# Keeping the residual transposed, with host layouts, a query norm folded into the exponential, and a router in row groups

## The chip, the cores and the metric

The kernel runs on one core of one Trainium2 chip. The metric is the device time of one execution in microseconds (us). Engines: PE is TensorE (matmuls; PEld its weight loads), DVE is VectorE, ACT is ScalarE, POOL is GpSimd, SP is the engine whose queue issues nearly all transfers. All data is float32.

## The reference, cut to what matters

One decoder layer on 256 tokens of width 1024:

```
p = rms_norm(h, norm_mix_g) @ w_in               # split: q, kc, vc, ks, vs, kw, vw, gates, r, k, v, loras
h = h + concat(nsa_mixer(p), rwkv7_mixer(p)) @ w_out
# cross-attention into 256 memory tokens, 4 heads of 256
q = rms_norm((rms_norm(h, norm_x_g) @ xq_w).reshape(.., 4, 256), xq_g)
k = rms_norm((rms_norm(mem, norm_mem_g) @ xk_w).reshape(.., 4, 256), xk_g);  v = memn @ xv_w
h = h + softmax(q k^T / 16) v @ xo_w
# mixture of experts, top 4 of 32, each 1024 -> 2048 -> clamped SwiGLU -> 1024
x2 = rms_norm(h, norm_ffn_g);  logits = x2 @ router_w + router_b
h = h + sum over the top 4 of softmax(top logits) * mlp_e(x2)
```

## The kernel before

The program is written engine by engine. Each engine runs its own list of instructions in order and waits on counting semaphores. Matmul results go to eight banks of PSUM; seven of them go round, and a tile may be written when the owner's `freed` semaphore has been reached. A weight tile is 1024x256, 1 MB; `JOBS` lists the tiles in order, three slots in SBUF hold them, and SP's queue loads job j when the last matmul of job j-3 is done (`job_in`, L1920).

The **front**. x is loaded by token rows (`h`, 128 tokens on the partitions, two halves). ACT squares it with a row sum, DVE scales the rows, PE transposes them (`turn_norm`, L334), DVE multiplies the gain in while it takes them from PSUM (`turned`, L1027), and `hnT` holds the normed input with features on the partitions. The gain itself comes as rows and is transposed, as are all small vectors (`vrows`, L1973 to L1988, many small transfers). Then follow projections of 16 matmuls each (`project`, L345): the loras, k, r, v of the RWKV part, the compression input, two jobs that give keys by features and values by tokens (`keys_job`, L411), two query jobs, and 24 gate columns (L446). Memory is normed and transposed in the same way as x after the first projection.

The **middle**. An order written out by hand (`core` and `fill`, L260 to L289) interleaves the RWKV chunks (a blocked triangular inverse, L535), the sparse attention, and the key and value projections of the memory (`xk_step`, `xv_step`). `xkn_step` (L1230 on DVE) norms the keys of a cross-attention head; `cmp_step` (L1128 on DVE) makes the input of the compression product (L471 on PE). The RWKV output of each row half ends in `yvar_step` (L1218).

**Behind it** four output jobs (L778 to L786) multiply with tokens on the output partitions (`rows_job`, L670); DVE adds to `h` by rows (L1302), PE transposes (`turn_block`, L763), DVE multiplies the next gain in (L1306). The token norm's root is got by rows, turned into a row by a diagonal matrix and a sum by ones (L798), and multiplied into the query projections (L1325). `CROSS` (L291) orders cross-attention: projection of a head, norm of its query (sum over squares by PE L666/L667, root by ACT, two DVE products L1331), scores (L806), transposes of the probabilities (L814), product with the values (L823). The exponential of ACT takes a constant scale 1/16 and a bias from the row maximum. Then four more output jobs (`xo_w`), the same residual, and the router (L833): for each token half and each of the eight k-steps a matmul with 32 moving columns. DVE chooses the top four (L1363 to L1390), PE counts places (L860 to L864), and `gather` (L868) fills 64 slots of an expert by a selection matrix.

The **experts**. A ring of six pieces of 2 MB holds one expert (12.6 MB); SP refills a piece when PE has used it (`item`, L2029); the first refill is issued when `half_used` shows that half of expert 0's first piece is used. Six pieces of expert 0 are loaded among the late front jobs (L2018 to L2023), and four pairs of 1 MB tiles of later experts ahead of time (`piece_ahead`, L2006) into buffers that become free. The last 2 MB piece of all comes in three parts (L2059 to L2061).

Of the kernel before, what the change touches and what calls it, by code (L numbers as in the profile page):

```python
# [12 lines left out]
P = 128  # L13
# [7 lines left out]
T = 256  # L21
TT = T // P
# [32 lines left out]
        ("w_in", C_KC), ("w_in", C_KS), ("w_in", C_KW), ("q", 0), ("q", 1), ("gl", C_GL),  # L55
# [5 lines left out]
J_LORA, J_K, J_R, J_V, J_KC, J_KS, J_KW, J_Q, J_GL, J_CMP, J_XK, J_XV, J_OUT, J_XQ, J_XO = \  # L61
    0, 1, 3, 5, 7, 8, 9, 10, 12, 17, 13, 18, 22, 26, 30
# [9 lines left out]
NV = sum(r for _, r in VROWS)  # L72

# [16 lines left out]
def build(nc, a, out):  # L90

    ctx = ExitStack()
    with ctx:
# [7 lines left out]
        def sb(name, *dims, dt=F32, rows=P):  # L101
# [4 lines left out]
        h = sb("h", TT, D)  # L106
        hnT = sb("hnT", KD, T)
        hn = sb("hn", 2048)
        wsl = sb("wsl", WSLOTS * 2048)
# [9 lines left out]
        vecs = sb("vecs", P)  # L119
        omka = sb("omka", 4)  # L120
        eps_col = sb("eps_col", 2)
        rw = sb("rw", KD, NE)
        rb = sb("rb", 3 * NE)
        rbb = sb("rbb", NE)
        psq = sb("psq", TT, 4)
# [8 lines left out]
        early = sb("early", 3680)  # L134
        masks4, masks3, identc = view(early, 0, 4, CH), view(early, 256, 3, CH), view(early, 448, CH)
        dist, mreset, vrows, perow = view(early, 512, T), view(early, 768, T), view(early, 1024, P), view(early, 1152, 2, P)
        blk, blk64, o256 = (view(early, 1408 + P * i, P) for i in range(3))
        sc_c, ptc, xsq, xrs = view(early, 1792, TT, 8, 16), view(early, 2048, 2, 2, P), view(early, 2560, 2, T), \
            view(early, 3072, T)
        distc, maskc, peT = view(early, 3328, TT, 16), view(early, 3360, TT, 16), view(early, 3392, 2, CMP // 2)  # L140
        cw2, gates, wend, vcmp = view(early, 3424, HD), view(early, 3488, TT, 24), view(early, 3536, 4, 4), \
            view(early, 3552, 2, HD)
        junk = xrs
# [31 lines left out]
        ksT, kwT = view(hn, 1024, T), view(hn, 1280, T)  # L175
        vs, vw = view(hn, 1536, TT, P), view(hn, 1792, TT, P)
# [6 lines left out]
        memx = view(qx, 0, TT, D)  # L183
# [7 lines left out]
        rsB = view(hn, 1024, T)  # L191
        diag = view(hn, 1280, TT, P)
        xs = view(hn, 0, 2, MEM)
        xpt = view(hn, 512, 2, 2, P)

        hf = hnT[:, :, :].rearrange("p a b -> p (a b)")
# [31 lines left out]
        def wjob(j, n=256):  # L228
            return slot(j)[:, 0:8 * n].rearrange("p (k n) -> p k n", k=8)
# [55 lines left out]
        for i, step in enumerate(core):  # L285
            order.append(step)
            if i >= start:
# [3 lines left out]
        CROSS = [("project", 0), ("project", 1), ("norm", 0), ("project", 2), ("norm", 1), ("score", 0), ("score", 1),  # L291
                 ("project", 3), ("norm", 2), ("turn", 0), ("turn", 1), ("norm", 3)]
        for n in range(0, 2 * X_H, 2):
            if n:
                CROSS += [("turn", n), ("turn", n + 1)]
            if n + 2 < 2 * X_H:
                CROSS += [("score", n + 2), ("score", n + 3)]
            CROSS += [("pv", n), ("pv", n + 1)]
# [11 lines left out]

        NORMS = ["x", "mem"]

        @block.tensor
        def _(pe):
# [14 lines left out]
            def loaded(j):  # L329
                transfers = sum({"q": 4, "cmp": 2, "w_out": 3}.get(JOBS[i][0], 1)  # L330
                                for i in range(j % WSLOTS, j + 1, WSLOTS))
                pe.wait_ge(sem(f"weights_in_{j % WSLOTS}"), 16 * transfers)

            def turn_norm(which, src, freed):  # L334

                for tt in range(TT):
                    pe.wait_ge(sem("rows_normed"), 2 * NORMS.index(which) + tt + 1)
                    for half in range(2):
                        t = tile("turn", which, tt, half, freed=(freed, 2 * tt + half + 1))
                        for k in range(4):  # L340
                            c = (4 * half + k) * P
                            mm = pe.transpose(t[:, k * P:(k + 1) * P], src[:, tt, c:c + P], ident[:, :])
                        mm.then_inc(sem("tile_ready"), 1)
# [9 lines left out]
            pe.wait_ge(sem("ident_set"), 1)  # L353

            pe.wait_ge(sem("gain_in"), 16)
            t = tile("gain", freed=("gain", 1))
            pe.transpose(t[:, 0:8], vrows[0:8, :], ident[0:8, 0:8]).then_inc(sem("tile_ready"), 1)
            hn3 = view(hn, 0, TT, D)
            turn_norm("x", hn3, "xT")
            def rwkv_job(j):  # L360
                loaded(j)
                t = tile("job", j, freed=("job_taken", j + 1))
                project(t, wjob(j), hnT).then_inc(sem("tile_ready"), 1)

            pe.wait_ge(sem("xT"), 4)
            pe.wait_ge(sem("consts"), 1)
            for j in range(J_LORA, J_R + 2):
                rwkv_job(j)
                if j == J_LORA:

                    pe.wait_ge(sem("rows_in"), 16 * (len(VROWS) - 1) + 16 * 6)
                    t = tile("vecs", freed=("vecs", 1))
                    pe.transpose(t[:, 0:NV], vrows[0:NV, :], ident[0:NV, 0:NV])
                    for kind in range(2):
                        mm = pe.transpose(t[:, P + CMP // 2 * kind:P + CMP // 2 * (kind + 1)],
                                          perow[0:CMP // 2, kind, :], ident[0:CMP // 2, 0:CMP // 2])
# [1729 lines left out]
```

## Time and profile before

| | |
|---|---|
| median of the runs | 1353.94 us (1353.77 to 1357.16, 3 runs) |
| profiled execution | 1355.13 us, span 1353.4 us |
| PE busy | 1260.2 us (93%) |
| DVE, ACT, POOL busy | 351.1, 193.0, 43.1 us |
| from memory | 440.72 MB, 326 GB/s over the span |
| granted PE clock, mean | 0.980 of 2.4 GHz |

Times in rows are us from the span's start. A line Lnnn is a line of the kernel; one that belongs to a helper (L349, L677, L1018, L1515) carries the instructions of all its callers, so tile names tell them apart. A float32 matmul stands as two records.

### The profile page before, as it was taken

The numbers are of one execution on the slowest core, as the hardware profiler recorded it, in microseconds if no ns is written. First come the engines' busy times: TensorE is split into PE (matmuls) and PEld (weight loads), VectorE is DVE, ScalarE is ACT, GpSimd is POOL, SyncE is SP. The second block draws the span as 40 slices with busy tenths as digits, with TensorE's granted clock in tenths as the row PEclk, the third lists the DMA queues.
The fourth block names the chain that finished last, engine by engine and source line by source line (L and its number), as shares of the span: only waits on it lengthen the run. The fifth ranks groups of instructions, "written<-read, shape, count | busy, mean of one in ns | idle before, by whom it ended". The sixth has DMA issues, their size and how long they took to land.

```text
span 1353.4 us, 19305 instructions
## 1 busy us (share of the span) xinstructions
PE 1260.2 (93%) x7814; PEld 650.8 (48%) x7814; DVE 351.1 (26%) x843; ACT 193.0 (14%) x460; POOL 43.1 (3%) x98
## 2 busy tenths in 40 slices
PE   7999888879998999999989999999998999989897
PEld 6888777757777343332324334333333332323322
DVE  3364742232123621211112111111121111212111
ACT  3242234411131000000000000000000000000000
POOL 7100000200000000000000000000000000000000
PEclk9999988999998999999999999999999999999999
DMA  7354211118715899999999999999999999999996
GB/s 240 125 109 138 70 64 32 33 33 322 292 64 240 343 427 429 427 429 428 429 428 428 428 415 428 427 429 430 427 429 430 428 428 429 429 427 430 429 427 284
DMA packets 76563, 442.56 MB, mean 327 GB/s; under 512 B 18800, under 2 KB 49630, under 8 KB 51294
## 3 DMA queue, kind: packets, MB, share of 16 engines
q1 hardware_dynamic: 76350, 441.26, 79.8%
q8 instruction: 41, 0.67, 0.2%
q0 software_dynamic: 160, 0.52, 0.1%
q14 instruction: 12, 0.10, 0.0%
HBM read 440.72 MB, written 1.05 MB: 326 GB/s over the span
## 4 chain that ended last, share of the span: by engine, by line
PE 59%; DMA 34%; DVE 4%; ACT 1%; issue 1%; POOL 0%; SPq 0%; DVEq 0%; ACTq 0%
DMA sb_ring<-in_mlp_w 34%; PE ps L904 19%; PE ps L349 9%; PE ps L963 7%; PE ps L677 6%; PE ps L872 2%; PE ps L548 2%; PE ps L881 2%; PE ps L920 1%; PE ps L940 1%; PE ps L710 1%; PE ps L400 1%; PE ps L418 1%; DVE sb_qx L1018 1%; ACT sb_ring L1515 1%
## 5 line engine op out<-in xcount | busy, mean ns | idle before, releaser
L904 PE MATMUL ps<-sb_ring,sb_hnT 128*64 128x512 f32 x1984 | 445.4, 597 | 34.9 <-DMA sb_ring<-in_mlp_w 33.8
L904 PEld LDWEIGHTS ps<-sb_ring,sb_hnT 128*64 128x64 f32 x1984 | 134.8, 137 | 321.3 <-issue 253.5
L963 PE MATMUL ps<-sb_ring,sb_hnT 128*64 128x512 f32 x1024 | 228.5, 596 | 1.3 <-DMA sb_ring<-in_mlp_w 1.3
L1474 DVE TENSOR_SCALAR sb_early<-ps 128x256 f32<-128x256 f32 x64 | 27.2, 425 | 645.5 <-PE ps L904 645.4
L963 PEld LDWEIGHTS ps<-sb_ring,sb_hnT 128*64 128x64 f32 x1024 | 71.7, 137 | 134.6 <-issue 132.8
L1515 ACT ACTIVATE sb_early<-sb_early 128x256 f32<-128x256 f32 (+2 forms) x72 | 29.4, 409 | 526.5 <-DVE sb_early L1474 516.0
L349 PE MATMUL ps<-sb_hnT,sb_wsl 128*128 128x256 f32 x448 | 98.7, 380 | 1.9 <-DVE sb_hnT L1032 1.0
L349 PEld LDWEIGHTS ps<-sb_hnT,sb_wsl 128*128 128x128 f32 x448 | 84.9, 190 | 14.1 <-DVE sb_hnT L1032 1.2
L1515 ACT ACTIVATE sb_early<-ps 128x512 f32<-128x512 f32 (+4 forms) x44 | 23.0, 525 | 292.0 <-PE ps L963 269.1
L872 PE MATMUL ps<-sb_early,sb_h 128*128 128x128 f32 x512 | 61.8, 281 | 1.6 <-DVE sb_early L1354 1.6
L881 PE MATMUL ps<-sb_early 64*128 64x512 f32 x248 | 61.6, 615 | 0.0
L872 PEld LDWEIGHTS ps<-sb_early,sb_h 128*128 128x128 f32 x512 | 60.3, 197 | 1.8 <-DVE sb_early L1354 1.8
L1515 ACT ACTIVATE sb_hnT<-ps 128x256 f32<-128x256 f32 (+1 forms) x80 | 31.8, 397 | 47.4 <-PE ps L940 44.8
L1448 DVE TENSOR_TENSOR sb_hnT<-ps,sb_vecs 128x512 f32<-128x512 f32 x32 | 20.6, 686 | 68.7 <-PE ps L872 68.7
L940 PEld LDWEIGHTS ps<-sb_ident,sb_hnT 128*128 128x128 f32 x128 | 12.9, 141 | 50.6 <-issue 26.0
L920 PE MATMUL ps<-sb_hn,sb_hot 32*64 32x512 f32 x256 | 34.8, 613 | 1.4 <-DVE sb_hnT L1448 1.4
L677 PE MATMUL ps<-sb_wsl,sb_ox 128*128 128x256 f32 x128 | 31.2, 406 | 0.0
L881 PEld LDWEIGHTS ps<-sb_early 64*128 64x128 f32 x248 | 21.4, 186 | 19.8 <-issue 19.8
L677 PE MATMUL ps<-sb_wsl,sb_mixT 128*128 128x256 f32 x128 | 29.0, 385 | 1.4 <-DVE sb_mixT L1228 1.4
L548 PE MATMUL ps<-sb_ring 64*64 64x64 f32 x768 | 27.6, 233 | 1.8 <-DVE sb_ring L1171 1.3
L677 PE MATMUL ps<-sb_wsl,sb_qx 128*128 128x256 f32 x128 | 28.6, 381 | 0.5 <-ACT sb_qx L1515 0.5
L349 PE MATMUL ps<-sb_ox,sb_wsl 128*128 128x256 f32 x128 | 28.4, 380 | 0.0
(349 smaller groups left out, 980.9 us busy)
## 6 DMA issues: line engine op xcount, KB each, us to landing
sb_ring<-in_mlp_w SPq DMA_DIRECT2D x186, 2048.0 KB, 21.9
sb_wsl<-in_w_in SPq DMA_DIRECT2D x10, 1024.0 KB, 5.9
sb_wsl<-in_xk_w SPq DMA_DIRECT2D x4, 1024.0 KB, 4.9
sb_wsl<-in_xv_w SPq DMA_DIRECT2D x4, 1024.0 KB, 5.0
sb_wsl<-in_xq_w SPq DMA_DIRECT2D x4, 1024.0 KB, 9.7
sb_wsl<-in_xo_w SPq DMA_DIRECT2D x4, 1024.0 KB, 5.0
sb_wsl<-in_mlp_w SPq DMA_DIRECT2D x3, 1024.0 KB, 7.1
sb_ring<-in_mlp_w SPq DMA_DIRECT2D x3, 1024.0 KB, 7.1
```

The lines of the kernel that those rows point to most:

```text
L349: mm = pe.matmul(t[:, g * T:(g + 1) * T], w[:, k, g * P:(g + 1) * P], act[:, k, :], start=k == 0, stop=k == KD - 1)
L548: mm = pe.matmul(t[r, n * CH:(n + 1) * CH], BUF[lhs][r, m, :], moving, start=True, stop=True)
L677: mm = pe.matmul(t[:, tt * T:(tt + 1) * T], lhs(k, tt), w[:, k, :], start=k == 0, stop=k == KD - 1)
L872: mm = pe.matmul(psum[:, 4 + k // 4, k % 4 * PAIR:(k % 4 + 1) * PAIR], h[:, tt, k * P:(k + 1) * P], sel[:, tt, :], start=tt == 0, stop=tt ...
L881: mm = pe.matmul(psum[:, 2 * tt + o2, :], selgT[par][r, tt, :], yb[r, :], start=False, stop=False, skip_group_check=True)
L904: mm = pe.matmul(psum[64 * half:64 * half + 64, 4 + n, :], xgT[:, k, SLOTS * par:SLOTS * par + SLOTS], w[:, at + 512 * half:at + 512 * hal ...
L920: pe.matmul(psum[64 * half:64 * half + 64, 4 + n, :], hot[r, :], bias1[r, :], start=True, stop=False)
L940: mm = pe.transpose(psum[:, 6, m * P:(m + 1) * P], actv[:, m * P:(m + 1) * P], ident[:, :])
L963: mm = pe.matmul(psum[64 * o2:64 * o2 + 64, 7, :], actT[:, 2 * n + m, 64 * q:64 * q + 64], ring[:, at + 512 * o2:at + 512 * o2 + 512], sta ...
L1448: dve.tensor_tensor(xgT[:, 4 * n:4 * n + 4, :], view(psum[:, 4 + n, :], 0, 4, PAIR), bcast(g, P, 4, PAIR), ALU.mult).then_inc(sem("slots_i ...
L1474: dve.tensor_scalar(gl, psum[:, 4 + n, 0:256], 7.0, None, ALU.min).then_inc(sem("glu"), 1)
L1515: return act.activation(o, x, func, **kw)
```

## The change

Host: x and memory arrive transposed (features on partitions), all small vectors as one table `smalls`, each front weight tile as 128 contiguous rows of 8 KB (`w_front`), values and gates as one tile of 280 columns (`w_values`). The residual is kept as `hT`, features on partitions, to the end of cross-attention; only then PE transposes it to rows for the gather. RMS sums over features become sums on PE by a matrix of ones. The first projection takes the input before its norm; the root is multiplied in behind it. The query norm and the token norm of cross-attention become a scale per row of the exponential; the query gain is multiplied into the keys once. The router has 32 output rows and 256 moving columns, with four k-steps in four row groups that are summed with a turn back to token rows. GpSimd adds up squares. The last piece comes in two parts. The other parts of the diff rename buffers and counters accordingly.

```diff
-        ("w_in", C_KC), ("w_in", C_KS), ("w_in", C_KW), ("q", 0), ("q", 1), ("gl", C_GL),
+        ("w_in", C_KC), ("values", 0), ("keys", 0), ("q", 0), ("q", 1),
...
+            t = tile("job", J_LORA, freed=("lora_taken", 1))
+            w = wjob(J_LORA)
+            for half in range(2):
+                pe.wait_ge(sem("x_gained"), half + 1)
+                pe.wait_ge(sem("first_in") if half == 0 else sem("weights_in_0"), 16)
+                for g in range(2):
+                    for k in range(4 * half, 4 * half + 4):
+                        mm = pe.matmul(t[:, g * T:(g + 1) * T], w[:, k, g * P:(g + 1) * P], xg[:, k, :],
+                                       start=k == 0 and g == 0, stop=k == KD - 1, skip_group_check=True)
...
+            pe.wait_ge(sem("norm_summed"), 1)
+            t = tile("xss", freed=("rms_ready", 1))
+            pe.matmul(t[:, 0:T], ones[:, :], xss[:, 0, :], start=True, stop=True).then_inc(sem("tile_ready"), 1)
+            pe.wait_ge(sem("normed"), 2)
...
+                    for k in range(KD):
+                        mm = pe.matmul(t[:, 0:VALUES], hnT[:, k, tt * P:(tt + 1) * P], w[:, k, :],
+                                       start=k == 0, stop=k == KD - 1)
...
+            pe.wait_ge(sem("on"), 2)
+            wout = []
+            for j in range(2):
+                loaded(J_OUT + j)
+                wout.append(tile("wout", j, freed=("h_added", j + 1)))
+                wout_half(j, range(4), wout[j])
+            pe.wait_ge(sem("rwkv_out"), 2)
+            for j in range(2):
+                wout_half(j, range(4, KD), wout[j]).then_inc(sem("tile_ready"), 1)
...
+                        if j == 0 and g == 0 and k % 2 == 0:
+                            pe.wait_ge(sem("hn_scaled"), k // 2 + 1)
...
+            def xqnorm(i):
+                pe.wait_ge(sem("qx_squares"), i + 1)
+                t = tile("xqn", i, freed=("qx_scale", 2 * i + 1))
+                for tt in range(TT):
+                    mm = pe.matmul(t[:, NE * tt:NE * tt + NE], xsq[:, 0, tt * P:(tt + 1) * P], ones[:, 0:NE],
+                                   start=True, stop=True)
...
+                for k in (2 * j, 2 * j + 1):
+                    r = slice(NE * (k % 4), NE * (k % 4) + NE)
+                    mm = pe.matmul(logits[r, 0:T], rw[:, k, :], hnT[:, k, :], start=k < 4, stop=k >= 4,
+                                   skip_group_check=True)
...
+        CROSS = [("project", 0), ("project", 1), ("norm", 0), ("score", 0), ("score", 1), ("project", 2), ("norm", 1),
+                 ("score", 2), ("score", 3), ("turn", 0), ("turn", 1), ("pv", 0), ("pv", 1), ("project", 3), ("norm", 2),
+                 ("score", 4), ("score", 5), ("turn", 2), ("turn", 3), ("norm", 3), ("pv", 2), ("pv", 3),
+                 ("score", 6), ("score", 7), ("turn", 4), ("turn", 5), ("pv", 4), ("pv", 5),
+                 ("turn", 6), ("turn", 7), ("pv", 6), ("pv", 7)]
...
+                if j == 3:
+                    kx = kxT[:, :, :].rearrange("p (j c) t -> p j c t", c=2)
+                    for c in range(2):
+                        link(dve.tensor_scalar(kx[:, :, c], kx[:, :, c], vec("xq_norm_g", c), None, ALU.mult),
+                             "kx_normed" if c else "vector_step")
...
+                for j in range(4):
+                    b = ready(dve, name, j)
+                    part = hT[:, 2 * j:2 * j + 2, :]
+                    g = vec(gain, 2 * j, 2).unsqueeze(2)
+                    link(dve.tensor_tensor(part, view(psum[:, b, :], 0, 2, T), part, ALU.add), "h_added")
+                    link(dve.tensor_tensor(hnT[:, 2 * j:2 * j + 2, :], part, bcast(g, P, 2, T), ALU.mult), "hn_scaled")
...
+            for i in range(X_H):
+                pool.wait_ge(sem("qx_squared"), i + 1)
+                pool.tensor_tensor(xsq[:, 0, :], xsq[:, 0, :], xsq[:, 1, :], ALU.add).then_inc(sem("qx_squares"), 1)
...
+            first, x0, x1 = slot(J_LORA), hT[:, 0:4, :], hT[:, 4:8, :]
+            sp.dma_start(x0, a["x_T"][:, 0:4, :]).then_inc(sem("x_in_0"), 16)
+            sp.dma_start(smalls[:, :], a["smalls"]).then_inc(sem("smalls_in"), 16)
+            sp.dma_start(first[:, 0:1024], a["w_front"][0, :, 0:1024]).then_inc(sem("first_in"), 16)
+            sp.dma_start(x1, a["x_T"][:, 4:8, :]).then_inc(sem("x_in_1"), 16)
+            sp.dma_start(first[:, 1024:2048], a["w_front"][0, :, 1024:2048]).then_inc(sem("weights_in_0"), 16)
```

## Rows read from the trace of the kernel before

**Rows 1.** The page: granted clock and GB/s in 40 slices, and the chain's shares.

```profile
PEclk9999988999998999999999999999999999999999
...
GB/s 240 125 109 138 70 64 32 33 33 322 292 64 240 343 427 429 427 429 428 429 428 428 428 415 428 427 429 430 427 429 430 428 428 429 429 427 430 429 427 284
...
PE 59%; DMA 34%; DVE 4%; ACT 1%; issue 1%; POOL 0%; SPq 0%; DVEq 0%; ACTq 0%
```

**Rows 2.** Chain in order of time (start, us, what), the experts' end.

```profile
1305.85 26.82 DMA sb_ring<-in_mlp_w
```

**Rows 3.** SP's queue in order of time: ring refills.

```profile
444.05 13.08 SPq L2003 DMA_DIRECT2D sb_ring<-in_mlp_w  x5
```

**Rows 4.** Chain in order of time, start.

```profile
1.23 4.38 DMA sb_h<-in_x
...
12.66 7.17 PE ps L349 x32
...
22.03 27.63 PE ps L349 x128
```

**Rows 5.** VectorE's groups by form, 0 to 460 us (busy, mean ns, idle before).

```profile
L1302 DVE TENSOR_TENSOR sb_h<-ps,sb_h 128x512 f32<-128x512 f32 x8 | 5.5, 692 | 51.2 <-PE ps L677 51.2
...
L1082 DVE TENSOR_TENSOR sb_ring<-sb_ring 128x1024 f32<-128x1024 f32 x1 | 1.2, 1226 | 0.0
```

**Rows 6.** Line L1889 (ns minimum/median/maximum).

```profile
L1889 POOL TENSOR_TENSOR sb_vx<-sb_kxT x7: 1039/1040/1041, 27.9 to 69.1; 128x512 f32<-128x512 f32 x7
```

**Rows 7.** Timeline, a logarithm and an exponential of 256 columns on ScalarE.

```profile
352.97 0.47 ACT L1515 ACTIVATE sb_early<-ps,sb_eps_col 128x256 f32<-128x256 f32 x1
353.48 0.42 ACT L1515 ACTIVATE sb_early<-sb_early 128x256 f32<-128x256 f32 x1
```

**Rows 8.** Chain in order of time, keys, values and gates.

```profile
77.62 3.45 PE ps L349 x16
81.08 3.57 PE ps L418 x32
...
107.21 3.79 PE ps L451 x32
111.00 1.88 PE ps L436 x2
```

**Rows 9.** Windows of 2 us (busy, clock, DMA), and the chain behind the gap.

```profile
218.00:220.00 2.00, 0.00 (x0) 0.00 (x0) 0.92 (x4) 1.30 (x5) 0.89 (x1) 0.87 0.00 0
...
222.00:224.00 2.00, 2.00 (x6) 1.62 (x5) 0.00 (x0) 1.17 (x4) 0.00 (x0) 0.50 0.00 0
...
221.31 9.43 PE ps L677 x32
```

**Rows 10.** Line L1025.

```profile
L1025 DVE TENSOR_SCALAR sb_qx<-sb_qx,sb_st x2: 753/757/761, 18.7 to 19.5; 128x1024 f32<-128x1024 f32 x2
```

**Rows 11.** Timeline, last key norm and compression.

```profile
162.42 3.18 DVE L1136 TENSOR_TENSOR sb_mixT<-sb_mixT,sb_early 128x120 f32<-128x120 f32 x8
...
165.69 3.63 PE L471 MATMUL ps<-sb_mixT,sb_wsl 128*64 128x30 f32 x64 [4.76 <-issue]
```

**Rows 12.** Timeline of TensorE, output jobs and first query projection.

```profile
303.58 4.22 PE L677 MATMUL ps<-sb_wsl,sb_mixT 128*128 128x256 f32 x16
...
309.16 3.04 PE L677 MATMUL ps<-sb_wsl,sb_mixT 128*128 128x256 f32 x13 [1.35 <-DVE sb_mixT L1228]
...
336.81 7.17 PE L349 MATMUL ps<-sb_hnT,sb_wsl 128*128 128x256 f32 x32 [0.85 <-DVE sb_hnT L1306]
```

**Rows 13.** Waits of TensorE, 0 to 460 us (us, times, longest).

```profile
PE ps L814 <- DVE sb_hn L1342: 4.3, 5, 3.5
```

**Rows 14.** Timeline, crossed residual, router and gather.

```profile
392.59 7.17 PE L677 MATMUL ps<-sb_wsl,sb_qx 128*128 128x256 f32 x32 [0.53 <-ACT sb_qx L1515]
...
426.86 0.54 DVE L1018 SCALAR_TENSOR_TENSOR sb_early<-ps,sb_st,sb_rbb 128x32 f32<-128x32 f32 x2
...
433.95 5.72 PE L872 MATMUL ps<-sb_early,sb_h 128*128 128x128 f32 x32 [1.64 <-DVE sb_early L1354]
```

More of the change, by code:

```diff
@@ L329, in loaded @@
             def loaded(j):
[L330 to L343, printed above, removed]
+                pe.wait_ge(sem(f"weights_in_{j % WSLOTS}"), 16 * (j // WSLOTS + 1))
             def project(t, w, act, cols=2):
@@ L380, in _ @@
-            pe.wait_ge(sem("small_in"), 16 * 7)
+                if j == J_K:
+                    pe.wait_ge(sem("norm_summed"), 2)
+                    t = tile("mss", freed=("rms_ready", 2))
+                    pe.matmul(t[:, 0:T], ones[:, :], mss[:, 0, :], start=True, stop=True) \
+                      .then_inc(sem("tile_ready"), 1)
+            pe.wait_ge(sem("mem_in"), 32)
             pe.wait_ge(sem("lora_in"), 2)
@@ L858, in _ @@
+            for tt in range(TT):
+                mm = pe.matmul(t[:, tt * NE:(tt + 1) * NE], logT[:, tt * P:(tt + 1) * P], ident32[:, :],
+                               start=True, stop=True)
+            mm.then_inc(sem("tile_ready"), 1)
+            summed("crossed", 1)
             pe.wait_ge(sem("chosen"), 1)
@@ new lines, in sum_squares @@
+            def sum_squares(buf, n):
+                dve.wait_ge(sem("norm_squares"), 2 * n)
+                link(dve.tensor_tensor(buf[:, 0:4, :], buf[:, 0:4, :], buf[:, 4:8, :], ALU.add))
+                link(dve.tensor_tensor(buf[:, 0:2, :], buf[:, 0:2, :], buf[:, 2:4, :], ALU.add))
+                link(dve.tensor_tensor(buf[:, 0, :], buf[:, 0, :], buf[:, 1, :], ALU.add), "norm_summed")
+            sum_squares(xss, 1)
+            dve.wait_ge(sem("rms_ready"), 1)
+            for half in range(2):
+                ks = slice(4 * half, 4 * half + 4)
+                link(dve.tensor_tensor(hnT[:, ks, :], xg[:, ks, :], bcast(xrs.unsqueeze(1), P, 4, T), ALU.mult),
+                     "normed")
@@ new lines, in _ @@
+            link(dve.memset(shifted[:, :, :, 0:1], 0.0))
+            b = ready(dve, "job", J_LORA)
+            link(dve.tensor_tensor(shifted[:, 0, :, 1:T + 1], view(psum[:, b, :], 0, 2, T),
+                                   bcast(xrs.unsqueeze(1), P, 2, T), ALU.mult), "lora_taken")
+            link(dve.tensor_scalar(omka[:, :], vec("rwkv_k_a", 0, 4), -1.0, 1.0, ALU.mult, ALU.add))
+            sum_squares(mss, 2)
+            for half in range(2):
+                ks = slice(4 * half, 4 * half + 4)
+                g = vec("norm_mem_g", 4 * half, 4).unsqueeze(2)
+                link(dve.tensor_tensor(memT[:, ks, :], memT[:, ks, :], bcast(g, P, 4, T), ALU.mult))
@@ L1064, in _ @@
             mix(J_K)
+            dve.wait_ge(sem("rms_ready"), 2)
+            for half in range(2):
+                ks = slice(4 * half, 4 * half + 4)
+                link(dve.tensor_tensor(memT[:, ks, :], memT[:, ks, :], bcast(mss[:, 1, :].unsqueeze(1), P, 4, T), ALU.mult),
+                     "normed")
             mix(J_K + 1)
@@ L1781, in _ @@
             block_squares("crossed")
+            token_rs("crossed")
+            for half in range(2):
+                for tt in range(TT):
+                    b = ready(act, "rows", tt, half)
+                    link(f(h[:, tt, 512 * half:512 * half + 512], psum[:, b, :], ACT.Copy), "h_rows")
             act.wait_ge(sem("logits_shifted"), 1)
```

606 lines of the change are left out of this document (263 added, 343 removed).

## The prediction

> **What bounds the kernel now.** I read first the page's slices and the chain that ended last [rows 1]. From the fifteenth slice the transfers run at about 428 GB/s to the end, and the chain is TensorE for 59% and the expert weights' transfer for 34%; TensorE's share lies mostly in the front and in the experts' first half. The chain in order of time then shows who sets the end: the last rounds of the expert loop each wait for a ring of weights, the last one 26.82 us [rows 2]. So the end is the start of that stream plus a fixed amount of bytes. The transfer queue gives the start: the first refill of the ring is issued at 444.05, when half of the first tile of expert 0 has been used [rows 3]. The ring's first filling and the four tiles fetched ahead lie before that and are not late. Hence one rule for every edit: a microsecond by which expert 0 starts earlier or later is a microsecond of the whole, and an edit behind 444 us moves nothing. The last edit of the diff, one wait instead of two for the final piece, is such a one: TensorE reaches that piece after the last DMA wait of the chain, so I cost it at 0.
>
> Before 444 us the chain is TensorE's matmuls nearly without a break up to 142 us [rows 4, 8]; then it alternates between TensorE, VectorE and ScalarE. No link of it is a weight transfer, so the contiguous host layouts of the weights are worth 0 by themselves: the work that hides them is the projections, 6.91 us each (27.63/4 [rows 4]), that is 0.43 for a matmul of 256 columns; without that cover a weight tile of 1 MB would cost 2.4 us at 428 GB/s.
>
> **The start.** Now: 1 MB of x lands at 5.61, squares, scaling, transposes and gains follow, the first projection begins at 12.66, the second at 22.03, the lora products at 49.66 [rows 4]. After the change x comes transposed. By the rate of [rows 1] half of x lands at about 4.4, the table of small vectors at 4.9, half of the first weights at 6.2, the second half of x at 7.4, of the weights at 8.6. The gain product is a VectorE pass over 128x1024 from SBUF, 1.23 us [rows 5], so the first projection starts at 6.3, its second half at 9.75, and it ends at 13.2. Squares and their three adds (1.23, 0.69 and about 0.4) end at 11.1 behind it. Then a chain lies open: the sum by ones 0.43, logarithm 0.47 and exponential 0.42 [rows 7], two scalings of 1.23: the second projection starts at 17.2 instead of 22.03, -4.8. The sum over memory's squares adds 0.43 between projections. VectorE, ScalarE and GpSimd do the rest of the memory norm under the four projections that follow: -4.4.
>
> In that chain TensorE stands idle for about 3.5 us. The trace shows what such a gap can do: from 218 to 220 it did no work, the granted clock fell to 0.50, that is 1.2 GHz, and the next group of a projection's size took 9.43 us instead of 6.91 [rows 9]. I charge 2.4 us, with 0 and 3.5 (a fall to half through a whole projection) as bounds: +2.4. The Trainium skill (TensorE: Matmul & The Clock Gate, section "Why this matters for your kernels") says that idle stretches between bursts of matmuls send the engine back to its lower clock; this trace agrees in the gap from 218 to 220, and by that rule the gain of the start would be 2.0, without it 4.4.
>
> **Values, keys and gates.** Two jobs of 3.45 + 3.57 and the gates' 3.79 go, 17.83 us [rows 8]. In come 16 matmuls of 280 columns, 6.91 x 280/256 = 7.55, and one projection of 6.91: -3.4. After the gates' thin matmuls the next sum, 512 columns, took 1.88 instead of 0.86, which is the lower clock [rows 8]; with them gone I count -1.4 for it and the sums behind it. But they covered the copy and squares of the second query job (some 1.3 on ScalarE, from 0.47 for half as many columns [rows 7]), of which about 0.5 now lies open behind the other sum of 0.86. Together -4.3, between -2.5 and -4.8. Of VectorE's queue here, the key and query norms end about 4.5 us sooner and are next needed 8 us after that, so they don't take it back.
>
> **The query norm's gains.** They are multiplied into the keys at the end of the last key norm: two VectorE passes over 128x1024 with a scalar per partition, 0.76 each [rows 10]. They stand ahead of the eight adds (3.18 us) for which TensorE waits 4.76 us before the compression product [rows 11], so both lie on the path, and behind TensorE's wait stand the inversion's steps: +1.6, up to 2.5 if each runs at 1.23.
>
> **The output projection.** Now TensorE begins row tile 0 at 303.58, waits 1.35 us for row tile 1 at 309.16, and the query projection begins at 336.81 behind four groups of transposes and VectorE's residual [rows 12]. After: the attention halves of two jobs (6.9 us) fill the wait for the RWKV half, ready at 309.0; no transposes; the last residual hides, since the first six of eight k-steps of the query projection need only earlier blocks. The first half row tile ends at 307.80 (303.58 + 4.22) as now, and 27.64 - 3.45 of work is left: 332.0, so -4.8. The fourth output job and the query weights queue on SP behind ring pieces; the fourth lands by about 319.5 and is wanted at 325, query weights at 326.6 against 332, so nothing waits.
>
> **Cross-attention.** Out go one sum of 0.43 and four of 0.86 on TensorE; in come four thin ones of about 0.4 and the token sum of 0.8: -1.5. The waits at the turns were 4.3 us in all, the longest 3.5 [rows 13]; the low clock behind that one I put at 1.7 of the 2.4 above. In the new order the first turn of heads 0 and 1 waits for VectorE, which does the copy of the next projection (0.69), two norms' worth of small ops and two maxima before it: about 2.0 us open, at heads 1 and 2 again 2.0, then 1.2. So +0.9 of waits, -1.7 of clock: -2.3 in all. GpSimd's adds of squares (1.04 for 128x512 [rows 6], about 0.6 for 256 columns) lie under projections. Bounds: -5.5 with no wait open, +3 with three falls of the clock.
>
> **Crossed residual and router.** Now 34.3 us from the first output job at 392.59 to the first router operation at 426.86, and 7.1 more to the gather at 433.95 [rows 14]. After: four jobs 27.64, two router steps of about 0.65 between them, then in a row the residual 0.69, scaling 0.69, last router step 0.65, row transposes 0.9, the turn of the logits 0.4, the token sum 0.8, its root 0.55: 33.9. Two of the five counting sums leave the path to the gather, of which VectorE's gate work takes back some: -0.8. Together -1.2, bounds -3 and +2. The copies of h to rows (4 x 0.6 on ScalarE) end 3.5 us before the gather asks for them; GpSimd's bias transfers start earlier.
>
> **The sum.** -4.4 + 2.4 - 4.3 + 1.6 - 4.8 - 2.3 - 1.2 = -13.0 us. The profiled execution took 1355.13, 1.7 around its span of 1353.4, and stands 1.2 above the median of the runs, 1353.94; the sum gives 1342.1 for the profile and 1341 for the median. A change of 0.3% is 4.1 us, about what a measurement here can tell from none.
>
> **Rivals.**
> Better clock (0.17): the gap at the start does not lower the clock and the turns' waits close, as most projections of the trace run at 1.00 [rows 1]; against it, the gap from 218 to 220 [rows 9]. -2.4 and -4.6 more: 1334.
> Clock worse (0.15): the gap at the start and each of the three new waits lower it, and the gaps of the untouched middle fall less well. 3 x 1.7 and about 4 there: -13 + 9 = -4, 1350.
> Port (0.10): VectorE and GpSimd block each other. At the start two scalings and a gain product fall under GpSimd's building of masks, and the residual's scaling under an add of 1.04: at most one such operation each, some 2 us: 1343. In the trace the pass of 0.76 ran at 18.7 us beside GpSimd without a longer time [rows 10], which speaks against. The Trainium skill (SBUF — State Buffer, section "Who interferes with whom") has VectorE instructions with two SBUF inputs wait for GpSimd instructions that read SBUF; no run here shows it for such a pair yet.
> Open softmax chain (0.06), the slower one: from a projection's end to its probabilities run copy 0.69, square 0.63, add 0.6, sum 0.4, root 0.9, four small ops 0.7, maximum 0.4, exponential 0.7, product 0.4, with hand-overs about 6.5 us. Open at all four heads that is 26, of which I counted 5: +21, 1362. It decides once more than 18 of the 26 lie open; projections of 6.91 between the steps speak against.
>
> **How the numbers follow.** The forecast itself has 0.52, with a range of its own of 1336 to 1346 from the bounds of the start, the router and the middle's clock. The range of 1333 to 1350 takes in forecast and port, half of each clock rival: 0.78. Faster by over 0.3% (below 1349.9): 0.52 + 0.17 + 0.10 + half of 0.15 = 0.86; within: 0.08; slower: 0.06.
>
> **What would show it.** The second projection starting near 17 with a granted clock of 0.5 behind it; lora products near 47; the query norm's sums without a low clock behind them; the compression's wait grown to about 6.3; output jobs without a gap and the query projection straight behind; turns waiting 2.0, 2.0 and 1.2; the gather at about 421 and the first refill at about 431. The last two must have moved by as much as the end. It is wrong if the refill moves and the end doesn't, or if a wait stands in cross-attention that I don't have.

## The result and the profile after

| | kernel before | changed kernel |
|---|---|---|
| median, first comparison | 1354.06 (1353.77 to 1357.16, 6 runs) | 1348.74 (1347.37 to 1351.26, 6 runs) |
| median, second comparison, another time | 1354.05 (1353.06 to 1357.36, 9 runs) | 1348.90 (1348.33 to 1350.79, 5 runs) |
| profiled executions | 1355.13 and 1356.22 | 1347.37 and 1349.12 |

The ratio of the changed kernel to the one before is 0.9956 (95% interval [0.9942, 0.9970]), in the second comparison 0.9960 [0.9947, 0.9974]: 5.3 and 5.2 us shorter, where 13.0 were forecast. The forecast had the sign. The time lies near the upper end of its wide range, 1333 to 1350, and outside the 1336 to 1346 of the forecast alone. The start and cross-attention, counted as gains of 2.0 and 2.3, came out as losses.

The first profile after is the fastest of its six runs. The end still hangs on the start of the weights' stream. First the last long piece of the chain, then the first ring refill on SP's queue, in the changed kernel; they answer to [rows 2, 3]:

```profile
1299.46 25.49 DMA sb_ring<-in_mlp_w
```

```profile
437.03 22.32 SPq L1983 DMA_DIRECT2D sb_ring<-in_mlp_w  x7
```

The refill moved by -7.02 and the end of the profiled execution by -7.76. So the loss is to be looked for ahead of 437 us. The chain there (start, us, what), for [rows 4, 8]:

```profile
1.70 5.86 DMA sb_wsl<-in_w_front
...
7.69 8.83 PE ps L350 x32
16.53 0.45 PE ps L357 x2
...
20.62 8.86 PE ps L334 x32
...
50.63 4.82 PE ps L378 x24
...
78.58 7.55 PE ps L407 x32
86.13 13.81 PE ps L334 x64
...
112.83 6.91 PE ps L334 x32
```

TensorE in windows of that stretch (length, busy and records, granted clock, DMA share, GB/s):

```profile
9.00:10.00 1.00, 1.00 (x4) 1.00 1.03 430
...
13.00:14.00 1.00, 1.00 (x7) 1.00 0.95 401
...
18.00:20.00 2.00, 0.00 (x0) 1.00 0.94 369
...
22.00:24.00 2.00, 2.00 (x7) 0.50 0.00 0
```

Values with gates take 7.55 and keys with the first queries 13.81, as worked out. But the first projection lasts 8.83, not 6.91. It starts at about half rate: 4 matmul records reach into the microsecond from 9, 7 into that from 13, although the clock column stands at 1.00 for both. Behind the gap (no record from 18 to 20) the column does fall to 0.50, 1.2 GHz, and the second projection takes 8.86.

The compression, for [rows 11], in the timeline; VectorE's eight adds now stand behind 1.54 us of gains, and TensorE's wait has grown from 4.76 to 6.33:

```profile
160.98 3.17 DVE L1167 TENSOR_TENSOR sb_mixT<-sb_mixT,sb_smalls 128x120 f32<-128x120 f32 x8
...
164.25 3.62 PE L455 MATMUL ps<-sb_mixT,sb_wsl 128*64 128x30 f32 x64 [6.33 <-issue]
```

Output jobs, cross-attention and gather, from the chain, for [rows 12, 14]; then TensorE's waits from 300 to 395 us (us, times, longest), for [rows 13]:

```profile
298.15 29.22 PE ps L751 x128
327.37 6.91 PE ps L786 x32
...
356.92 3.05 PE ps L824 x16
...
372.75 3.29 PE ps L824 x16
...
385.90 14.08 PE ps L334 x64
...
426.80 5.81 PE ps L885 x32
```

```profile
PE ps L815 <- DVE sb_hn L1359: 6.0, 3, 2.3
...
PE ps L824 <- ACT sb_hn L1532: 0.5, 1, 0.5
```

The products behind the first two turns (the rows at 356.92 and 372.75) take 3.05 and 3.29 us for 16 records, the later ones 2.0: behind each of the two waits of 2.3 the granted clock fell to 0.50.

Cut at the same places, two profiles of each kernel give the account. The starts in us, then what each step changed:

| step ends with the start of | before | before, 2nd | after | after, 2nd | change | change, 2nd | forecast |
|---|---|---|---|---|---|---|---|
| lora products | 49.66 | 51.73 | 50.63 | 52.21 | +0.97 | +0.48 | -2.0 |
| first projection of memory's keys | 115.92 | 119.79 | 112.83 | 114.42 | -4.06 | -5.85 | -4.3 |
| compression product | 165.69 | 169.56 | 164.25 | 165.84 | +1.65 | +1.65 | +1.6 |
| last variance sum | 301.72 | 301.03 | 296.08 | 297.97 | -4.20 | +0.66 | 0 |
| first query projection | 336.81 | 336.13 | 327.37 | 329.15 | -3.80 | -3.92 | -4.8 |
| projection of cross-attention's output | 392.59 | 392.61 | 385.90 | 387.67 | +2.75 | +2.04 | -2.3 |
| gather | 433.95 | 433.97 | 426.80 | 428.56 | -0.46 | -0.47 | -1.2 |
| sum | | | | | -7.15 | -5.41 | -13.0 |

Two rows carry the miss in both pairs: the start (by 2.5 to 3.0) and cross-attention (by 4.3 to 5.1). The row of -4.20 is no work of the change: between compression and the last variance sum the two kernels do the same, and in the first profile of before that stretch held more low clock than in the second (TensorE was busy 113.89 us there against 109.29). The group of 9.43 in [rows 9] is part of it: in the second profile it took 6.91, behind the same wait of 2.25. So the 4.2 in the first pair's 7.15 are luck.

### The profile page after: what moved, and what is told of

The parts are those of the page before. It is cut to its first block, busy times and chain, and to the rows that moved or that the text cites. A ratio compares the mean times of both kernels' runs of the same rounds, so it can differ in the third digit from the quotient of the medians.

```text
span 1345.6 us, 18997 instructions
## 1 busy us (share of the span) xinstructions
PE 1249.0 (93%) x7700; PEld 636.5 (47%) x7700; DVE 357.0 (27%) x843; ACT 191.1 (14%) x434; POOL 60.3 (4%) x107
## 4 chain that ended last, share of the span: by engine, by line
PE 58%; DMA 34%; DVE 4%; issue 1%; ACT 1%; POOL 0%; SPq 0%; DVEq 0%; ACTq 0%
DMA sb_ring<-in_mlp_w 34%; PE ps L917 20%; PE ps L334 8%; PE ps L976 7%; PE ps L885 2%; PE ps L751 2%; PE ps L661 2%; PE ps L786 2%; PE ps L894 2%; PE ps L532 2%; PE ps L933 1%; PE ps L824 1%; PE ps L953 1%; PE ps L350 1%; PE ps L407 1%
## 5 line engine op out<-in xcount | busy, mean ns | idle before, releaser
L917 PE MATMUL ps<-sb_ring,sb_hT 128*64 128x512 f32 x1984 | 445.6, 597 | 35.4 <-DMA sb_ring<-in_mlp_w 34.4
L917 PEld LDWEIGHTS ps<-sb_ring,sb_hT 128*64 128x64 f32 x1984 | 134.7, 137 | 322.1 <-issue 252.8
L976 PE MATMUL ps<-sb_ring,sb_hT 128*64 128x512 f32 x1024 | 228.4, 596 | 0.0
L976 PEld LDWEIGHTS ps<-sb_ring,sb_hT 128*64 128x64 f32 x1024 | 71.6, 137 | 133.3 <-issue 131.5
L885 PE MATMUL ps<-sb_early,sb_hnT 128*128 128x128 f32 x512 | 61.9, 281 | 0.8 <-DVE sb_early L1370 0.8
L334 PEld LDWEIGHTS ps<-sb_hnT,sb_wsl 128*128 128x128 f32 x288 | 55.8, 194 | 12.4 <-DVE sb_hnT L1061 4.1
L885 PEld LDWEIGHTS ps<-sb_early,sb_hnT 128*128 128x128 f32 x512 | 60.4, 197 | 0.9 <-DVE sb_early L1370 0.9
L1465 DVE TENSOR_TENSOR sb_hT<-ps,sb_smalls 128x512 f32<-128x512 f32 x32 | 20.6, 686 | 68.7 <-PE ps L885 68.7
L953 PEld LDWEIGHTS ps<-sb_ident,sb_hT 128*128 128x128 f32 x128 | 12.9, 140 | 50.6 <-issue 26.0
L894 PEld LDWEIGHTS ps<-sb_early 64*128 64x128 f32 x248 | 21.3, 186 | 19.8 <-issue 19.8
L1532 ACT ACTIVATE sb_hT<-ps 128x256 f32<-128x256 f32 x64 | 24.0, 375 | 44.7 <-PE ps L953 44.7
L751 PE MATMUL ps<-sb_mixT,sb_wsl 128*128 128x256 f32 x128 | 29.4, 394 | 0.0
L334 PE MATMUL ps<-sb_qx,sb_wsl 128*128 128x256 f32 x128 | 28.4, 381 | 0.5 <-ACT sb_qx L1532 0.5
L786 PE MATMUL ps<-sb_hnT,sb_wsl 128*128 128x256 f32 x128 | 28.4, 380 | 0.0
```

The costliest lines, as they stand in the source:

```text
L334: mm = pe.matmul(t[:, g * T:(g + 1) * T], w[:, k, g * P:(g + 1) * P], act[:, k, :], start=k == 0, stop=k == KD - 1)
L751: mm = pe.matmul(t[:, g * T:(g + 1) * T], w[:, k, g * P:(g + 1) * P], mixT[:, k, :], start=k == 0 and g == 0, stop=k == KD - 1, skip_group ...
L786: mm = pe.matmul(t[:, g * T:(g + 1) * T], w[:, k, g * P:(g + 1) * P], hnT[:, k, :], start=k == 0, stop=k == KD - 1)
L885: mm = pe.matmul(psum[:, 4 + k // 4, k % 4 * PAIR:(k % 4 + 1) * PAIR], h[:, tt, k * P:(k + 1) * P], sel[:, tt, :], start=tt == 0, stop=tt ...
L894: mm = pe.matmul(psum[:, 2 * tt + o2, :], selgT[par][r, tt, :], yb[r, :], start=False, stop=False, skip_group_check=True)
L917: mm = pe.matmul(psum[64 * half:64 * half + 64, 4 + n, :], xgT[:, k, SLOTS * par:SLOTS * par + SLOTS], w[:, at + 512 * half:at + 512 * hal ...
```

## The experiments

Each is the changed kernel with one edit unless said otherwise. Ratios are to the kernel before in the same comparison; 0.001 is 1.35 us. Beside four of the runs (fillers ahead of the turns, gains as one product, compression first, all together) the kernel before had a median of 1352.49 (17 runs), lower than the 1354.05 to 1354.18 elsewhere, so for these four the distance from the changed kernel is taken from the ratios.

**Both kernels once more.** No edit.

> The kernel before once more, for a second profile of its start. Theory (its transposes run TensorE in, so that its start is steady): second projection at 22.0 and lora products at 49.7 within 0.5 us. Rival (the start varies by 2 us from execution to execution in either kernel): 51 or more.

> The changed kernel once more, for a second profile. Theory (its first profile had a lucky start: four other kernels with the same start began the lora products at 49.6 to 53.6, it at 50.6): 52 or so, and a profiled time nearer to the median of 1348.7. Rival (the first profile is typical and the others' starts differ because of their changes): 50.6 within 0.5.

Measured: before 1356.22 in its one run, lora products at 51.73, as the rival had it; the changed kernel 1348.90, ratio 0.9960 [0.9947, 0.9974], lora products at 52.21, as expected. Both starts vary by 2 us: the kernel before isn't steady, its first projection took 7.17 in one profile and 9.01 in the other. So a start is compared over several profiles: seven have the changed kernel's start as it is, two of its own and five of kernels edited elsewhere. In them the lora products begin at 49.60 to 53.58, in the middle one at 52.21; the first profile after, with 50.63, had an early start.

**A filler ahead of the first projection.**

```diff
+WARM = 32
...
+            pe.wait_ge(sem("eps_set"), 1)
+            for _ in range(WARM):
+                pe.matmul(t[:, 0:P], ones[:, :], ones[:, :], start=True, stop=True)
             for half in range(2):
                 pe.wait_ge(sem("x_gained"), half + 1)
...
```

> The first projection of the changed kernel took 8.83 us instead of 6.91, with half-rate matmuls up to about 11.2 us although the rows show a granted clock of 1.00. Here TensorE multiplies a tile of ones by itself 32 times while the first transfers are under way, up to about 7 us. Theory (an engine that has done nothing before runs its first matmuls at half rate): the first projection takes about 7.1 us, the second starts at 18.8 instead of 20.6, and the whole is 1.8 us shorter, 1347 for the median. Rival (the second half of x and of the weights comes late, or the transfers slow the matmuls): the first projection stays at 8.8 and the time at 1348.7.

Measured: 1348.20, 0.9954 [0.9942, 0.9966]. The chain of its start:

```profile
1.35 9.34 PE ps L348 x64
10.69 6.91 PE ps L354 x32
...
21.88 8.86 PE ps L335 x32
...
51.89 4.82 PE ps L380 x24
```

The filler took 9.34 us where the same columns take 6.91 at full rate, so it ran into the slow stretch itself, and 1.6 us past the landing of the first half of the weights (issued at 1.70, landed 7.4 later). The first projection then took 6.91. So the half rate came with the engine's first work, whether it multiplied ones or x; 32 fillers were too many for a gain.

**A filler in the gap ahead of the second projection.**

```diff
+            loaded(J_K)
+            t = tile("job", J_K, freed=("job_taken", J_K))
+            for k in range(8):
+                pe.matmul(t[:, 0:T], wjob(J_K)[:, k, 0:P], xg[:, k, :], start=True, stop=True)
             pe.wait_ge(sem("normed"), 2)
...
```

> Eight matmuls whose result is overwritten stand in the 3.66 us gap ahead of the second projection; the wait for the scaled x itself stays. Theory (the low clock behind the gap costs what the second projection took over 6.91, 1.95 us): the second projection takes 6.9 us, and the whole is 1.9 us shorter, 1346.8. Rival (the clock falls at some later place instead, or the filler runs past the end of the wait): 1348.7 or up to 0.5 above.

Measured: 1347.73, 0.9954 [0.9941, 0.9967]; within the noise of the changed kernel. Its chain:

```profile
7.67 9.95 PE ps L350 x32
...
21.85 7.17 PE ps L334 x32
...
50.18 4.82 PE ps L385 x24
```

The second projection took 7.17, without a low clock. In the kernel with an order for each engine (below) it took 7.17 as well, with the gap open; in the seven other profiles with an open gap it took 8.86 to 9.87. So the fall behind this gap comes in most executions, not in all, and one profile doesn't settle what the filler did. Its first projection took 9.95, where the first profile after had 8.83.

**The second projection without the norm.** TensorE multiplies x with its gain alone, and VectorE applies the norm to the product.

```diff
+            loaded(J_K)
+            t = tile("job", J_K, freed=("lora_taken", 2))
+            project(t, wjob(J_K), xg).then_inc(sem("tile_ready"), 1)
             pe.wait_ge(sem("normed"), 2)
             pe.wait_ge(sem("consts"), 1)
-            for j in range(J_K, J_R + 2):
+            for j in range(J_K + 1, J_R + 2):
...
             sum_squares(mss, 2)
+            take_scaled(J_K)
...
```

> The second projection takes x with its gain but without its norm, as the first does, and VectorE multiplies its result by the norm while it copies it; so TensorE has 6.9 us of work where it stood idle. Theory (gap and low clock both count for the end): 3.66 + 1.95 = 5.6 us shorter, 1343.1, lora products at 45 instead of 50.6. Rival (VectorE's queue, now one copy of 0.69 longer and with memory's norm behind it, becomes the bound ahead of the lora products): 2 us or less, 1346.7 or above.

Measured: 1345.39, 0.9938 [0.9922, 0.9953], that is 3.4 us under the changed kernel, between the 5.6 of the theory and the 2 of the rival.

```profile
8.53 9.83 PE ps L350 x32
...
18.80 13.81 PE ps L334 x64
...
46.85 4.82 PE ps L381 x24
```

Two projections run as one piece of 13.81. The lora products come 3.8 us sooner than in the first profile after and 5.4 sooner than in the second. TensorE has no wait left between the first projection and them, so VectorE's queue is no bound here; the first projection at half rate (9.83) is what is left.

**Both together, with 17 fillers instead of 32.** The edits of the filler ahead of the first projection, with `WARM = 17`, and of the second projection without the norm.

> The changed kernel with only the start altered: 17 matmuls of ones ahead of the first projection, and the second projection on x without its norm. Theory (first projection at half rate, gap, and low clock behind it are the whole of what the start lost): lora products at 44.5 as with all parts together, that is 6 to 9 us earlier, the whole 1348.7 - 7 = 1341.7. Rival (without an earlier landing of weights the start gains what the second projection alone gave, lora products at 46.9): 1345.4.

Measured: 1340.07, 0.9898 [0.9882, 0.9914]: 8.8 us under the changed kernel in the same comparison.

```profile
1.34 6.76 PE ps L348 x34
8.11 6.91 PE ps L354 x32
...
15.45 13.81 PE ps L335 x64
...
43.51 4.82 PE ps L383 x24
```

The first projection takes 6.91 although it begins at 8.11, with the same transfers under way (414 to 446 GB/s from 8 to 12 us, 418 to 442 in the first profile after). Without fillers it took 9.83 and 9.97 in two kernels where it began later than that, at 8.53 and 8.54. That rules out late operands and the transfers as the cause of its length. Lora products at 43.51, 7.1 to 8.7 sooner: the theory.

**Cross-attention in the order of before.**

```diff
+        CROSS = [("project", 0), ("project", 1), ("norm", 0), ("project", 2), ("norm", 1), ("score", 0), ("score", 1),
+                 ("project", 3), ("norm", 2), ("turn", 0), ("turn", 1), ("norm", 3)]
...
```

> Only cross-attention's order goes back to that of the kernel before: the fourth projection stands ahead of the first turn, the scores of head 1 and its turns behind it. Theory (the new order makes the gaps): cross-attention takes 54 to 55 us instead of 58.5, the whole 3.5 to 4.5 us shorter, 1344.7. Rival (the norm as scale of the exponential lengthens the chain to the probabilities, whatever the order): 57 or more in cross-attention, 1348 or above.

Measured: 1344.32, 0.9924 [0.9911, 0.9938], 4.4 to 4.6 under the changed kernel, and cross-attention 53.47 instead of 58.53. Windows over the whole of cross-attention (length; busy and records of PE, PEld, DVE, ACT, POOL; clock; DMA share; GB/s), in before, after, and this kernel with its waits:

```profile
336.81:392.59 55.78, 50.76 (x259) 43.77 (x259) 16.69 (x51) 17.61 (x47) 0.00 (x0) 0.97 0.53 195
```

```profile
327.37:385.90 58.53, 51.13 (x266) 44.31 (x264) 15.48 (x54) 17.20 (x48) 4.16 (x5) 0.94 0.51 208
```

```profile
328.72:382.19 53.47, 49.06 (x264) 43.03 (x264) 15.46 (x54) 17.19 (x48) 4.16 (x5) 0.97 0.55 228
...
PE ps L818 <- DVE sb_hn L1362: 3.6, 4, 2.8
```

TensorE's idle time was 5.02 before, 7.40 after, and is 4.41 here; its busy time, with the low clock in it, 50.76, 51.13 and 49.06. So the rest of the change takes 2.3 off cross-attention (3.0 against the second profile of before), and its new order put 5.1 on.

**Fillers ahead of the turns.**

```diff
+                t = tile("xp", n, freed=("xpt", n + 1))
+                for _ in range({0: 5, 2: 5, 4: 3}.get(n, 0)):
+                    pe.matmul(t[:, 0:T], ident[:, :], kxT[:, 0, :], start=True, stop=True)
                 pe.wait_ge(sem("xprobs"), n + 1)
-                t = tile("xp", n, freed=("xpt", n + 1))
```

> Matmuls of 256 columns whose result is overwritten stand ahead of the turns of heads 0 (five of them), 1 (five) and 2 (three) in cross-attention; the order and the waits stay. Theory (the low clock behind the first two gaps costs 2.9 us of the 58.5): the products behind the turns take 1.9 instead of 3.05 and 3.29, cross-attention 56, the whole 2.5 us shorter, 1346.2. Rival (the 58.5 are made by the order's waits alone, or the fillers run past the end of the waits): 58 or more, 1348.7.

Measured: 1346.60, 0.9946 [0.9927, 0.9965], by the ratios 1.4 to 1.9 us under the changed kernel, which is not clear of the noise; the start of its profile was the latest of all (lora products at 53.58). Cross-attention 55.64. The products behind the turns, and the waits:

```profile
359.86 1.94 PE ps L826 x16
...
374.64 1.87 PE ps L826 x16
...
PE ps L817 <- DVE sb_hn L1361: 0.9, 4, 0.2
```

1.94 and 1.87 instead of 3.05 and 3.29 are 2.5 of the 2.9 by which cross-attention is shorter, and the granted clock stands at 1.00 over the whole of it (0.94 in the first profile after). So the low clock behind the gaps is worth up to 2.9 of the 58.5, as expected.

**An order for each engine.** The fourth projection stands ahead of the first turn on TensorE; VectorE finishes heads 0 and 1 before it copies that projection.

```diff
+        CROSS_PE = steps_of("P0 P1 N0 S0 S1 P2 N1 S2 S3 P3 N2 T0 T1 S4 S5 V0 V1 T2 T3 N3 S6 S7 V2 V3 "
+                            "T4 T5 V4 V5 T6 T7 V6 V7")
+        CROSS_DVE = steps_of("P0 P1 N0 S0 S1 P2 N1 S2 S3 T0 T1 T2 T3 P3 N2 S4 S5 T4 T5 N3 S6 S7 T6 T7")
+        CROSS_ACT = steps_of("P0 P1 N0 S0 S1 P2 N1 S2 S3 P3 N2 T0 T1 S4 S5 V0 V1 T2 T3 N3 V2 V3 S6 S7 "
+                             "T4 T5 V4 V5 T6 T7 V6 V7")
...
```

(P project, N norm, S score, T turn, V product with the values.)

> Cross-attention's steps in an order of each engine's own: the fourth projection stands ahead of the first turn on TensorE, while VectorE finishes the probabilities of heads 0 and 1 ahead of its copy, and the scores of head 2 stand between turns and products. Theory (the cross-attention's 58.5 us hold 6.0 of open turn waits, 2.9 of low clock behind them and about 2 of other waits, all caused by the order): about 9 us shorter, 1340, cross-attention some 49 us. Rival (the chain from the last projection to its probabilities, some 10 us, comes open at heads 2 and 3 instead): 3 us or less.

Measured: 1341.01, 0.9905 [0.9892, 0.9919], 7.7 under the changed kernel by the medians, 6.9 by the ratios; cross-attention 50.88:

```profile
325.54:376.42 50.88, 48.36 (x266) 43.07 (x264) 15.49 (x54) 17.19 (x48) 4.16 (x5) 0.97 0.59 240
...
PE ps L828 <- ACT sb_hn L1536: 1.9, 1, 1.9
```

No turn waits any more; one product waits 1.9 for ScalarE's copy. The chain behind the last projection stays covered, against the rival.

**The gains as one product.**

```diff
+            link(dve.tensor_tensor(kgain[:, :], vec("xk_norm_g", 0, 2), vec("xq_norm_g", 0, 2), ALU.mult))
...
-                if j == 3:
-                    kx = kxT[:, :, :].rearrange("p (j c) t -> p j c t", c=2)
...
```

> The query gains are multiplied with the key gains once, as a product of 128x2, and the two passes over 128x1024 at the end of the last key norm are gone. Theory (they lie open ahead of the compression product): its wait falls from 6.33 to about 4.75, and the whole is 1.6 us shorter, 1347.1. Rival (the passes are covered by the inversion's steps): the wait falls and a later one grows by as much, 1348.7.

Measured: 1348.53 (1346.10 to 1354.66, 12 runs), 0.9973 [0.9956, 0.9990]: no gain to be seen; by the ratios it is 1.8 to 2.3 us above the changed kernel, within the noise.

```profile
160.00 4.75 issue
164.75 3.63 PE ps L456 x64
168.38 2.93 PE ps L533 x64
```

The wait fell from 6.33 to 4.75, by 1.58 as expected. From the compression on to the last variance sum, though, this profile took 133.81 where the two of the changed kernel took 131.83 and 132.13, and the group behind the compression 2.93 instead of 2.17 and 2.20. So the passes do lie in the wait. The rival, by which a later wait takes their 1.6 back, is not excluded: what became of them isn't settled, as the stretch scatters by more than that.

**Compression ahead of the last key norm.**

```diff
-        fill = [("xkn", 3), ("cmp",), ("cmpout",), ("cmpsc",)]
+        fill = [("cmp",), ("xkn", 3), ("cmpout",), ("cmpsc",)]
```

> The compression step stands ahead of the last key norm in every engine's order, nothing else changes. Theory (the wait of 6.33 is made by the key norm's reciprocal 1.75, products 1.01 and gains 1.54 and by the root ahead of them, while VectorE had idled 4.79 us): the wait of 6.33 closes nearly, and what is kept at the end is 4 to 6 us, 1343 to 1345. Rival (the key norm, now behind it, makes the inversion's next step on VectorE wait as long): less than 1.5 us.

Measured: 1340.65, 0.9906 [0.9886, 0.9925], by the ratios 6.8 to 7.3 us under the changed kernel, more than the 4 to 6 expected. The chain:

```profile
154.31 3.01 PE ps L532 x96
...
157.60 2.06 PE ps L455 x64
159.65 2.01 PE ps L532 x64
```

The compression begins at 157.60 straight behind the inversion's products, at full clock (2.06 for its 64 records instead of 3.62). Lora products to last variance sum took 238.80 instead of 245.45 and 245.76: 6.7 and 7.0 in the profiles.

**All of these together** (17 fillers, second projection without the norm, an order for each engine, gains as one product, compression first).

> Together: 17 matmuls of ones ahead of the first projection, the second projection on x without its norm, cross-attention's steps in an order of each engine's own, query and key gains as one product, compression ahead of the last key norm. If the gains add up (about 1.8 by the warm engine, 3.4 to 5.6 by the start's gap, 7.7 by the order as measured, 6 by fold and compression together): 1348.7 - 19 = 1330. If the transfers of the start or the middle's chains take a part back: 1334 to 1337.

Measured: 1324.05 (1323.74 to 1328.21, 5 runs), 0.9799 [0.9775, 0.9823], the fastest of all: 28.4 us under the kernel before in the same comparison and, by the ratios, 21.3 under the changed one, more than the 19 expected. The parts measured alone give, by the ratios, 8.4 for the start, 6.9 for the order and 6.8 for the compression, less 2.3 for the gains: 19.8. So they add up within the noise. Its cross-attention, as a window:

```profile
313.64:363.41 49.77, 46.84 (x266) 41.72 (x264) 15.47 (x54) 17.18 (x48) 4.17 (x5) 1.00 0.60 245
```

At a granted clock of 1.00 the same work keeps TensorE busy for 46.84; what the other windows hold above that, 4.29 after and 2.22 in the order of before, I put down to low clock. Their clock columns alone, 0.94 and 0.97, would make it 3.5 and 1.6 (my estimate).

## Why the prediction was wrong

**The rule held to 0.8 us.** Refill and end moved together (-7.0 and -7.8, in the second pair -6.3 and -7.1). The difference, 0.7 and 0.8, lies behind the refill, where I had 0: the last wait for the ring ended 888.6 and 888.8 us after the refill in the two profiles before, 887.9 in both after. What saves that isn't traced. From the gather to the refill the second pair gained 0.85 more, because the kernel before took 6.67 for its gather in that profile instead of 5.73.

**The start failed: "-4.4 + 2.4".** The term that was mis-sized is the first projection. I had it from 6.3 to 13.2; it ran from 7.69 to 16.53, and in the second profile from 9.20 to 18.11. In the first profile 1.4 of the 3.3 us by which it ended late comes from the weights (half of them landed at 7.56 instead of 6.2: by the slices of the start the transfers moved 109 to 377 GB/s up to 6.75 us, not the 428 I had reckoned with), and 1.9 from matmuls at half rate; in the second it is 2.9 and 2.0 of 4.9. No edit tests the late landing by itself. In the kernel before, 16 transposes of x stood directly ahead of that projection and took part of the slow stretch: 3.40 and 3.68 us in the two profiles, where memory's 16 took 1.97. The change removes them, and I counted their time without asking what would run at half rate in their place. How much they spared the projection stays open: behind them it took 7.17 in one profile and 9.01 in the other. From the projection's end on I was nearly right: 4.09 to the second projection where I had 4.0, and 1.95 of low clock behind the gap where I had 2.4. The Trainium skill (TensorE: Matmul & The Clock Gate, section "What's actually happening") calls the throttled clock the engine's default state, which activity releases. The durations here agree, 6.91 to 7.14 behind the fillers against 8.83 to 10.15 without; the granted-clock column doesn't show it.

**Cross-attention failed: "+0.9 of waits, -1.7 of clock", -2.3 in all.** The work fell about as forecast: on TensorE sums of 0.81 and four times 0.36 came in for 0.43 and four times 0.86, -1.6 where I had -1.5. TensorE's idle time grew by 2.4 instead of 0.9, as the turns waited 6.0 and products 0.5 more. The clock was the larger error, by an estimated 3.6: I let the fall behind the old 3.5 us wait vanish with that wait, and expected waits of 2.0 to cost none. Both waits of 2.3 were followed by 1.2 GHz (granted clock 0.50), the third, of 1.4, was not. With 46.84 as the work at full clock, and 1.5 more for the old form (my estimate of the removed sums), low clock cost some 2.4 before and 4.3 after. That the order made it, not the norm's new place, is shown by putting the old order back (-5.1 in the window, 4.5 in the time).

**The other terms.** Values, keys and gates: -4.06 and -5.85 for -4.3; in the second pair the kernel before paid more low clock behind its thin matmuls. Gains: +1.65 twice for +1.6 at the start of the compression; that they count at the end isn't shown, since the kernel without the two passes was not faster. Output projection: -3.8 and -3.9 for -4.8; its jobs took 29.22 where I had 28.4 by leaving too little for the low clock at their start. Residual and router: -0.46 and -0.47 for -1.2.

**The rivals.** Clock worse (1350, chance 0.15) came nearest: the clock fell at the start and behind two turns, as it says. It didn't have the first projection. Better clock is out. Of the softmax chain 6.5 us lay open, not 18. The port exists, but at a small price; the pass of [rows 10], which I held against it, has one wide SBUF input, those here have two. VectorE's two scalings in the changed kernel, and GpSimd's operations of 32 columns under them:

```profile
18.08 2.48 DVE L1061 TENSOR_TENSOR sb_hnT<-sb_hn,sb_early 128x1024 f32<-128x1024 f32 x2 [5.08 <-ACT sb_early L1532]
18.17 1.25 POOL L1873 TENSOR_TENSOR sb_ident<-sb_ident 128x32 f32<-128x32 f32 x1
19.50 1.18 POOL L1874 TENSOR_TENSOR sb_ident<-sb_ident 128x32 f32<-128x32 f32 x1
...
20.75 0.25 POOL L1875 TENSOR_TENSOR sb_ident<-sb_ident 128x32 f32<-128x32 f32 x1
```

GpSimd's addition takes 0.25 alone (at 20.75) and 1.25 and 1.18 under a scaling of 1.24 with two SBUF inputs. The other way round, in the profile with the gains as one product, a GpSimd operation begun 0.07 ahead of the scalings:

```profile
18.90 0.59 POOL L1873 TENSOR_TENSOR sb_early<-sb_ring 128x192 f32<-128x192 f32 x1
18.97 2.87 DVE L1062 TENSOR_TENSOR sb_hnT<-sb_hn,sb_early 128x1024 f32<-128x1024 f32 x2 [6.21 <-ACT sb_early L1529]
```

The two scalings took 2.87 instead of 2.48 there: 0.4 us on the path, against the 2 that the rival had. The Trainium skill (SBUF — State Buffer, section "Who interferes with whom") says that such a pair contends for a port and that who begins first holds the other up; these two traces agree, one for each direction.

## What to carry to other kernels

A step that is removed from the beginning of a kernel may have been the one that ran at TensorE's first, slow rate, and what follows it takes its place: price the first real matmuls at half rate, or put cheap ones ahead, just enough to end when the operands land. A wait costs its length and often the low clock behind it, and in-order engines make such waits: give each engine its own order of steps, and fill a gap with work that can be made independent of what is awaited (a product taken before its norm). Before single terms of 2 us are argued from one profile, take a second: the low clock alone moved one unchanged stretch by 4.6 us.

## What the runs showed of the hardware that was not expected

- TensorE's first matmuls ran at about half the rate while the granted-clock column read 1.00: 32 fillers took 9.34 us for 6.91 of work, 17 took 6.76 for 3.67.
- The same wait of 3.7 to 4.0 us ahead of the second projection was followed by 7.17 for 6.91 of work in one profile and by 8.86 to 9.87 in seven others.
- A GpSimd operation of 0.25 us took 1.2 under a VectorE pass with two SBUF inputs.
